# A four-layer sequence backbone: real-input Fourier mixing, residual additions kept as a stored difference, and the short convolution moved from TensorE to GpSimd

## What was changed

- Fourier branch. The projection writes the branch with tokens on the partitions (the activations are the stationary operand, the weights move) and VectorE adds the bias row; it stores `vd`, 512 values a token, with no channel transform. The first step makes only the 64 real numbers that a real input of 64 samples needs, for two time phases at once, in 32 matmuls where there were 64. The second step makes frequencies 0 to 32 of 64, real and imaginary parts; ScalarE copies them to SBUF; then TensorE applies the channel transform, the mirrored frequencies with a negated weight, and VectorE multiplies by the gate, the mirrored ones with reversed strides. The loads of the last stage are issued by GpSimd's queue in the convolution stage.
- Residual. In an even layer only one block (the first latent one) is loaded and added in the output product. The other eight are stored as `dx`, the gated output alone. The odd projection loads x and `dx`, VectorE adds them in two halves per block, and the sum is stored to `xres`; the normalisation of the next block comes later in each block. `hand_over` does not wait for stores of x any more.
- Attention. GpSimd makes the three-tap convolution and its gate, six operations on 128x512 values for each channel block. The score matmuls add the mask to the two outer key tiles only, and the middle one has a matmul of its own.

```diff
-        def hand_over():
+        def hand_over(end=False):
             for e in engines:
                 for name, s in B.sems.items():
-                    if s.n and not name.startswith("ld_win"):
+                    if s.n and (end or not name.startswith(("ld_win", "st_x"))):
                         e.wait_ge(None if B.counting else (s, s.n))
...
+            if early(l):
+                for k in (2, 1):
+                    sp.wait_ge(at("xso", l - 1, NB - k) if l % 2 else at("xst", l - 1, NB - k))
+            if l % 2 and j >= 3:
+                sp.wait_ge(at("xsp", l, j - 2))
+            sp.e.dma_start(out=X[j % 2][:, :, :nt], in_=(xres if l - l % 2 != layers[0] else xin_d)[:, :, t0:t0 + nt]
                            ).then_inc(*inc("ld_x%d" % (j % 2), "x", l, j, by=16))
...
+                        if kind == "b":
+                            for c in range(KC):
+                                i = pe.e.matmul(bank(2 + t % 4), hT[j % 2][:, c, ci * 128:(ci + 1) * 128],
+                                                Win[:, c, 1536:2048], start=c == 0, stop=c == KC - 1)
+                        else:
+                            i = lin(bank(2 + t % 4), Win, m, hT[j % 2], nt)
                         i.then_inc(*inc("pe_done", "mm", l, t))
...
-                        if g >= 16:
-                            for n in tiles(j)[g - 16:g - 15]:
-                                k = n - tiles(j)[0]
-                                for h in range(2):
-                                    pe.wait_ge(at("ev", l, j, "b", 2 * h))
-                                    pe.wait_ge(at("ev", l, j, "b", 2 * h + 1))
-                                    if n:
-                                        pe.wait_ge(at("pqe", l, n - 1, h))
-                                    for g2 in range(2):
-                                        i = pe.e.matmul(bank(6 + h)[:, g2 * 256:(g2 + 1) * 256],
-                                                        bvT[j % 2][:, 2 * h + g2, k * 128:(k + 1) * 128],
-                                                        fwc[:, 2 * h + g2], start=True, stop=True)
-                                    i.then_inc(*inc("pe_done", "pq", l, n, h))
...
-                        elif kind == "b":
-                            if j >= 2:
-                                act.wait_ge(at("pq", l, tiles(j - 2)[-1], 1))
-                            act.e.activation(bvT[j % 2][:, ci, :nt], p, AF.Identity, bias=bW(m, stx)).then_inc(
-                                *inc("act_done", "ev", l, j, "b", ci))
...
+                        if kind == "b":
+                            n = tiles(j)[ci]
+                            dve.wait_ge(at("mm", l, t))
+                            dve.wait_ge(at("brow", l, stx))
+                            if n >= 4:
+                                dve.wait_ge(at("vd", l, n - 4))
+                            dve.e.tensor_tensor(vo[n % 4], bank(2 + t % 4), brow[:, stx], ALU.add).then_inc(
+                                *inc("dve_done", "ev", l, j, "b", ci))
...
-            zsrc = pqd[0:NTX].rearrange("n (a t) w -> (n a) t w", a=2).rearrange("a (m r) w -> a r m w", r=8)
+            zsrc = vd[0:NTX].rearrange("n (a q t) w -> (n a) q t w", a=2, q=2)
...
-            S1 = [[range(max(0, NR * (16 * k + g - 8)), min(64, NR * (16 * k + g - 7))) for g in range(16)]
+            S1 = [[range(max(0, NR * (16 * k + g - 8)), min(32, NR * (16 * k + g - 7))) for g in range(16)]
...
-                        sp.e.dma_start(out=sT[0:2 * N1, n - 3:n + 1, :], in_=A1[n // 4 % 2][0:2 * N1]).then_inc(
-                            *inc("st_t%d" % (n // 4 % 2), "sT", l, n // 4, by=16))
-                    if n % 8 == 7 and n // 8 + 2 < 8:
+                        for q in range(2):
+                            sp.e.dma_start(out=sT[32 * q + n - 3:32 * q + n + 1].rearrange("t r e -> r t e"),
+                                           in_=A1[n // 4 % 2][q * N1:(q + 1) * N1]).then_inc(
+                                *inc("st_t%d%d" % (n // 4 % 2, q), "sT", l, n // 4, q, by=16))
...
-                for jk in range(N1 // 8):
+            def pool_second():
+                pool.wait_ge(at("cv", l, NS - 1, 15))
+                for n in range(8):
+                    for q in range(2):
+                        pool.wait_ge(at("sT", l, n, q))
+                for k in range(2):
                     for c in range(2):
-                        sp.e.dma_start(out=A2[c * 64:(c + 1) * 64, 8 * jk:8 * jk + 8, :],
-                                       in_=sT[c * N1 + 8 * jk:c * N1 + 8 * jk + 8].rearrange("k t e -> t k e")).then_inc(
-                            *inc("back%d%d" % (jk, c), "A2", l, jk, c, by=16))
-                    if jk == 0:
-                        sp.e.dma_start(out=f2, in_=f2_d).then_inc(*inc("ld_f2", "f2", l, by=16))
+                        pool.e.dma_start(out=A2[c * 64:(c + 1) * 64, k * H // 2:(k + 1) * H // 2, :],
+                                         in_=sT[:, c * H + k * H // 2:c * H + (k + 1) * H // 2, :]).then_inc(
+                            *inc("ld_A2%d%d" % (k, c), "A2", l, k, c, by=16))
+                    if k == 0:
+                        pool.e.dma_start(out=f2, in_=f2_d).then_inc(*inc("ld_f2", "f2", l, by=16))
+                pool.e.dma_start(out=gB, in_=sB).then_inc(*inc("ld_gBf", "gB", l, by=16))
+                pool.e.dma_start(out=vc, in_=vd[NTX:NTILES].rearrange("n p w -> p n w")).then_inc(
+                    *inc("ld_vc", "vc", l, by=16))
...
+                if add:
+                    dve.e.scalar_tensor_tensor(xb[:, m, :nt], bank(banks[m % len(banks)])[:, :nt],
+                                               modc[l][:, 16 + m, stx:stx + 1], xb[:, m, :nt], ALU.mult,
+                                               ALU.add).then_inc(*inc("dve_done", "res", l, key, m))
+                else:
+                    dve.e.tensor_scalar(xb[:, m, :nt], bank(banks[m % len(banks)])[:, :nt],
+                                        modc[l][:, 16 + m, stx:stx + 1], None, ALU.mult, ALU.bypass).then_inc(
+                        *inc("dve_done", "res", l, key, m))
...
+            YG = [("e", e, min(4, H + 1 - e)) for e in range(0, H + 1, 4)] + [("c", 0, 0)]
+            CG = [("d", e, min(8, H + 1 - e)) for e in range(0, H + 1, 8)] + [
+                ("m", e, min(8, H - e)) for e in range(1, H, 8)] + [("c", 0, 0)]
...
-                    sp.e.dma_start(out=xres[:, :, p0:p0 + pn], in_=X[q % 2][:, :, :pn]).then_inc(
-                        *inc("st_x%d" % (q % 2), "xso", l, q - 2, by=16))
-                    if q < NB:
+                    sp.e.dma_start(out=(xres if q - 2 == F else dx)[:, :, p0:p0 + pn], in_=X[q % 2][:, :, :pn]
+                                   ).then_inc(*inc("st_x%d" % (q % 2), "xso", l, q - 2, by=16))
+                if q == F:
+                    if q >= 2:
                         sp.wait_ge(at("xso", l, q - 2))
-                        if q - 2 == F:
-                            sp.wait_ge(at("hT", nl, 0, KC - 1))
-                if q < NB:
                     sp.e.dma_start(out=X[q % 2][:, :, :nt], in_=(xres if l != layers[0] else xin_d)[:, :, t0:t0 + nt]
                                    ).then_inc(*inc("ld_x%d" % (q % 2), "xd", l, q, by=16))
+                if q < NB:
+                    if q == 0:
+                        sp.wait_ge(at("s2", l, 3, NY - 1))
                     sp.e.dma_start(out=mixA[q % 2][:, :, :nt], in_=sC[:, :, t0:t0 + nt]).then_inc(
                         *inc("ld_mix%d" % (q % 2), "mixA", l, q, by=16))
...
+            def pe_second(g):
+                for i_, (kind, e, k) in enumerate(YG):
+                    n = g * NY + i_
+                    if n >= 4:
+                        pe.wait_ge(at("yv", l, (n - 4) // NY, (n - 4) % NY))
+                    if kind == "e":
+                        for x in range(k):
+                            i = pe.e.matmul(bank(n % 4)[:, x * 128:(x + 1) * 128],
+                                            A2[:, (e + x) % H, g * 128:(g + 1) * 128], f2[:, e + x, :],
+                                            start=True, stop=True)
+                    else:
+                        pe.wait_ge(at("vc", l))
+                        pe.wait_ge(at("dftc"))
+                        for q in range(2):
+                            for n_ in range(NTC):
+                                i = pe.e.matmul(bank(n % 4)[:, q * LC:(q + 1) * LC], vc[:, n_, g * 128:(g + 1) * 128],
+                                                dftc[:, q, n_, :], start=n_ == 0, stop=n_ == NTC - 1)
+                    i.then_inc(*inc("pe_done", "s2", l, g, i_))
+            def pe_channels(g):
+                pe.wait_ge(at("yv", l, g, NY - 1))
+                pe.wait_ge(at("fwc", l, 1))
+                for i_, (kind, e, k) in enumerate(CG):
+                    n = g * NG + i_
+                    if n >= 4:
+                        pe.wait_ge(at("yb", l, (n - 4) // NG, (n - 4) % NG))
```

(130 more changed lines are left out.)

271 lines of the change are left out of this document (126 added, 145 removed).

## The computation

```python
def _fourier_mix(v, fw):                      # v: (b, l, 512), 4 groups of 128
    vg = v.reshape(b, l, B_GROUPS, B_GROUP_DIM).astype(jnp.float32)
    f = jnp.fft.fftn(vg, axes=(1, 3), norm='ortho').real.astype(v.dtype)
    return jnp.einsum('blgd,gde->blge', f, fw).reshape(b, l, B_WIDTH)

def _even_mix(h, ...):
    a_val, a_glu, a_gate, b_val, b_gate = _split(h @ w_in, [512] * 5)
    u = a_val * jax.nn.sigmoid(a_glu)
    u = jax.nn.silu(_layernorm(_dwconv(u, a_conv_w) + a_conv_b, a_ln_g, a_ln_b))   # 31 taps
    y_a = (u @ a_pw_w + a_pw_b) * jax.nn.silu(a_gate)
    y_b = _fourier_mix(b_val, b_fw) * jax.nn.silu(b_gate)
    return jnp.concatenate([y_a, y_b], axis=-1) @ w_out

def _odd_out(cb, cc, cx, cg, att, ag, c_conv_w, w_out):
    y_c = cb * _dwconv(cc * cx, c_conv_w) * jax.nn.silu(cg)                        # 3 taps
    y_d = att * jax.nn.silu(ag)     # windowed attention, 8 heads, sink, context keys
    return jnp.concatenate([y_c, y_d], axis=-1) @ w_out

# every layer: x = x + gate * mix(rmsnorm(x, g) * (1 + scale) + shift)
```

## The kernel as it stood

| what | value |
|---|---|
| time, median of 3 runs | 3899.73 us (3803.32 to 4028.58) |
| the profiled execution's own time | 3810.91 us |
| its span, slowest core | 3809.3 us (cores 3776.4 to 3809.3) |
| busy TensorE, VectorE, ScalarE, GpSimd | 3004.8 (79%), 1816.1 (48%), 1633.4 (43%), 667.6 (18%) us |
| moved by DMA | 498.10 MB |
| granted TensorE clock, mean of the core | 0.912 |
| share of the chain that ended last: TensorE, DMA, VectorE | 57%, 12%, 8% |

### One profiled run, no edit

One profiled execution on the slowest core, in us unless ns is written; L12 is line 12 of the kernel. 1 busy time (PEld: TensorE's weight loads), 2 busy tenths in 40 slices (PEclk: granted clock), 3 DMA queues, 4 the chain that ended last, 5 costly groups with the idle time before them and its releaser, 6 DMA issues.

```text
span 3809.3 us, 52050 instructions; the slowest of 8 cores (3776.4 to 3809.3 us)
## 1 busy us (share of the span) xinstructions
PE 3004.8 (79%) x16957; PEld 1516.0 (40%) x17234; DVE 1816.1 (48%) x2580; ACT 1633.4 (43%) x2545; POOL 667.6 (18%) x625
## 2 busy tenths in 40 slices
PE   3999665385999978888879996635869999688886
PEld 2444542232444444344434455413334444344442
DVE  2343433232444447777733435323334454677773
ACT  2555564001333326555526556630013333477775
POOL 0101001002111212222201010000022222234434
PEclk9999897597999989999989998866889999899998
DMA  8433575867433244342373336767773331412332
GB/s 160 131 116 107 135 177 140 214 239 195 127 111 105 73 95 116 88 134 84 106 175 124 116 103 152 181 145 225 243 191 105 106 99 54 118 41 89 111 111 89
DMA packets 328804, 498.10 MB, mean 131 GB/s; under 512 B 62816, under 2 KB 171616, under 8 KB 328032
## 3 DMA queue, kind: packets, MB, share of 16 engines
q1 hardware_dynamic: 270112, 346.64, 29.9%
q0 software_dynamic: 58432, 148.13, 16.3%
HBM read 369.65 MB, written 166.20 MB: 141 GB/s over the span
## 4 chain that ended last, share of the span: by engine, by line
PE 57%; DMA 12%; DVE 8%; issue 7%; SPq 6%; ACT 5%; POOL 4%; another core or an unknown queue 0%; DVEq 0%; POOLq 0%; ACTq 0%
PE ps L397 28%; PE ps L1714 5%; PE ps L962 4%; PE ps L1681 3%; PE ps L1670 3%; SPq L709 3%; POOL arena L1198 3%; DMA xres<-X 3%; DMA arena<-sC 2%; PE ps L1652 2%; DVE taps_s L1837 2%; SPq L727 2%; PE ps L1653 2%; PE ps L328 2%; DVE arena L1847 1%
## 5 line engine op out<-in xcount | busy, mean ns | idle before, releaser
L397 PE MATMUL ps<-arena 128*128 128x512 bf16 (+1 forms) x6298 | 1381.9, 378 | 12.7 <-DVE fwc L585 3.8
L397 PEld LDWEIGHTS ps<-arena 128*128 128x128 bf16 x6432 | 639.1, 100 | 716.1 <-issue 57.2
L1809 ACT ACTIVATE arena<-ps 128x512 bf16<-128x512 f32 x640 | 377.6, 597 | 287.2 <-PE ps L1670 269.8
L1837 DVE TENSOR_REDUCE taps_s<-ps 128x1 f32<-128x640 f32 (+2 forms) x528 | 413.3, 802 | 115.6 <-PE ps L1654 101.6
L962 PE MATMUL ps<-arena 128*128 128x512 bf16 (+1 forms) x1130 | 259.4, 393 | 75.2 <-DMA arena<-sC 69.5
L1670 PE MATMUL ps<-arena 128*128 128x512 bf16 x640 | 247.9, 387 | 78.2 <-DVE arena L1847 25.2
L1714 PE MATMUL ps<-arena 128*128 128x512 bf16 (+1 forms) x1068 | 235.5, 373 | 2.8 <-DVE arena L1822 0.6
L1652 PE MATMUL ps<-mask_s,identb_s 128*128 128x384 bf16 (+1 forms) x512 | 169.9, 332 | 63.9 <-DMA arena<-sD 31.2
L1084 ACT ACTIVATE arena<-X 128x4096 bf16<-128x4096 f32 x2 | 7.2, 3616 | 495.9 <-DVE X L972 495.9
L1681 PE MATMUL ps<-arena 128*128 128x512 bf16 x593 | 187.9, 385 | 34.6 <-DVE arena L1847 33.6
L813 PE MATMUL ps<-arena 128*128 128x256 bf16 (+1 forms) x1440 | 179.7, 279 | 43.8 <-DMA X<-pqd 24.8
(11 more groups left out here) (146 smaller groups left out, 3778.9 us busy)
## 6 DMA issues: line engine op xcount, KB each, us to landing
X<-xres SPq DMA_DIRECT2D x45, 2048.0 KB, 10.2
xres<-X SPq DMA_DIRECT2D x24, 2048.0 KB, 9.2
X<-xin SPq DMA_DIRECT2D x16, 2048.0 KB, 12.0
arena<-win POOLq DMA_DIRECT2D x10, 2048.0 KB, 24.8
pqd<-arena POOLq DMA_DIRECT2D x68, 256.0 KB, 2.5
sA<-arena POOLq DMA_DIRECT2D x32, 512.0 KB, 3.7
sB<-arena POOLq DMA_DIRECT2D x32, 512.0 KB, 3.8
X<-pqd SPq DMA_DIRECT2D x32, 512.0 KB, 9.5
```

Source lines behind the costliest of these rows:

```text
L397: i = pe.e.matmul(out[:, :nt], Win[:, c, m * 128:(m + 1) * 128], h[:, c, :nt], start=c == 0, stop=c == KC - 1)
L1809: act.e.activation(pT[s % 2][:, i, :], rbank("st", s, i), AF.Exp).then_inc(*inc("act_done", "P", l, s, i))
L1837: dve.e.reduce_max(acc[g % 2][:, h:h + 1], unit(g, h)[0], AX.X, negate=True).then_inc(*inc("dve_done", "mx", l, g, h))
```

## Forecast, written ahead of the run

It took transfers to bound the stretch before the even output product, x traffic around that product, and TensorE the even projection and attention. Sum: 3809 - 60 - 100 - 32 - 30 - 40 + 20 = 3567 us; predicted 3570, between 3470 and 3680.

## On the chip

Change in run time: +4.4%.

| kernel | median us (range) | runs |
|---|---|---|
| before | 3851.53 (3799.07 to 4028.58) | 4 |
| changed | 3981.34 (3943.15 to 4056.88) | 4 |

The ratio of the changed kernel to the kernel before is 1.044, 95% interval 1.029 to 1.060: slower by about 4%, where 6% faster was forecast.

A forecast was written before the change was run, and what follows sets the result against it.

The forecast's parts named there:

- just fits: Attention: GpSimd's 7 us of convolution plus 4 us old work fit a 14.8 us step; 20 us gained per layer, 40 in all.
- strongest way to the other side: Attention: GpSimd's chain ahead of each gate product stretches all 66 steps by 7 us, about 4050 us; chance of slower 0.03.
- The size of the convolution: Attention: GpSimd's six operations per channel block, at 1157 ns as for its product with the gate, make 7 us.
- The odd projections: Odd projections: two VectorE additions per block and later normalised input, against an earlier start; 10 us slower per layer, 20 in all.
- The output product: Even layers' output product: without x loads for eight of nine blocks, about 148 us for 198; 100 us gained in all.
- The convolution stage and the front: Even layers: front gains 30 us per layer, 60 in all; convolution stage gains 15 per layer, 30 in all.
- The projection of the even layers: Even projection: 136 small matmuls fewer, 20 us busy per layer, a few more for the bias row; 32 us gained in all.

## Review

### Why the prediction was wrong

**The main cause.** The short convolution on GpSimd, 9.0 us for each of 68 channel blocks, was put into a loop that every tile step of attention goes through: gate product, output matmul, score matmul, exponential, GpSimd's second selection, the convolution, the next gate product. With nothing but that convolution put back on TensorE and VectorE, the kernel took 3743 to 3760 us where the changed one took 3943 and more, 0.984 of the kernel before. With all of it left on GpSimd and only moved ahead of the two selections in GpSimd's list, core 0's span fell from 3930.8 to 3758.0 us and the attention stages from 593 and 682 to 542 and 580 us (554 and 562 before the change). GpSimd was busy 383 of 460 us in the middle of layer 1's attention then, and 368 of 497 before the move. So it was not the engine, nor its busy time, but the place in its list. The move alone shows that, in one run of 3768 us; with two more small edits on top the kernel took 3757 and 3758 us.

**The step of the prediction that failed.** It set 7 us of convolution beside 4 us of old work against a step of 14.8 us, said that it "just fits", and booked 20 us of gain for each attention stage. That compares an engine's busy time with the step's length. It takes for granted that the engine's idle time can be used, but GpSimd's idle time was waiting: 2 to 3 us of every step it waits for the second pair of exponentials, and those wait, over TensorE's list, for GpSimd's own last product. What counts is the way round: 1.1 + 9.0 + 1.2 us on GpSimd and 3.6 to 4.0 us through the other engines, 14.9 to 15.3 us in two steps read from the trace; most plain steps took 14.3, with 3.2 us through the others. Before, a step took 14.9 us, with TensorE busy nine tenths of it. At that length every further piece in that list is added whole: the zeroing (3.5 us) makes one step in four 19.7 us, and in the last layer the final scaling (9.8 us at once) makes another 25.9. In the last layer the scaling also holds back a block's store, and with it the load of x: VectorE waited 32.6 us for that in four waits, where it had been 2.4 us in one. Measured, the stages lost 39 and 120 us, where 20 us of gain was booked for each. With the zeroing split and the scaling made by VectorE between its maxima, the last stage took 596 us for 682, with the convolution still where it was.

The prediction did name this as its strongest way to the other side, that the chain on GpSimd stands ahead of each gate product. But it gave it 3 in 100 and sized it as if all steps grew by the whole 7 us (4050 us). It came out between. In the middle of layer 1 plain steps did not grow at all (14.3 us), the steps with one more piece did. At the start of the stage, where no output product stands between the tiles yet, plain steps grew too: GpSimd's products with the gate started 12.4 to 13.5 us apart before, and 14.3 to 15.3 us after.

**The size of the convolution.** All six operations were priced at the 1157 ns of a two-input product. The three multiplications by a tap, with one input in bf16 and the output in f32, take 1563 ns each on 128x512, the additions 1268 ns; with the waits it is 9.0 us, not 7. The Trainium skill, "GPSIMD Engine Reference", section "Engine selection", puts elementwise work on VectorE, with GpSimd about two times slower for two inputs and near line rate for one. For two inputs the trace agrees roughly: VectorE made the product with the gate in 683 ns and GpSimd takes 1163 ns. For one input it does not: the one-input operation is the slowest of the six.

**TensorE's clock.** A lost clock was no term of the sum. The granted clock was 1.00 before the 5.45 us wait for the gate product. TensorE did nothing between 1666 and 1671 us. Between 1671 and 1676 us the granted clock was 0.68 on the mean, so part of these 5 us ran at the lower of its two levels (1.2 GHz) and part at the higher (2.4 GHz), and from 1676 on it was 1.00 again. Over the middle of layer 1's attention it was 0.92 where it was 0.99, and in layer 3's stage 0.85 where it was 0.98. So a wait like this costs more than its length. The Trainium skill, "TensorE: Matmul & The Clock Gate", section "What's actually happening", says that the throttled state is the default and activity releases it. The trace agrees: the clock was low behind the wait and full again once TensorE worked.

**The odd projections.** The prediction booked 10 us for each, for two additions a block; they lost 52 and 50. An addition itself takes 2.29 us. What was missed is that VectorE runs its list in order, and the first addition of the stage waits 41.0 us for its 1 MB load, issued behind the weights and x. TensorE waits 34.4 us behind it, and the first block takes 97 for 69 us. Each other block is about 3 us longer, with TensorE waiting at its end, on the transposes. With the addition back in the even layers, the normalisation at its old place and everything else as changed, the projections took 475 and 450 us and the kernel 3882 to 3898 us: the other blocks were back at 51 to 53 us, but the first still took 85. So 36 and 38 us belong to the stored difference, and the 16 and 12 that are left go with a wait for the load of x at the start of the stage (45.7 us on ScalarE, where it was 30.5), whose cause was not looked into.

**The output product.** 100 us were booked, 31 measured (162 and 165 to 150 and 146 us). The length was read too high: each of the two stretches of 198 us held 30 us that were not the product but its end and the handing over, and TensorE's 130 busy us in 162 left only 32 us to win. It won 12 and 19 of them. That the product comes near TensorE's time without the loads of x was right for most of it: in layer 0 TensorE was busy in all of the first 89 us, at a granted clock of 1.00. Then it stood still once, for 28 us, where the kernel before had waited 30.4 us in six waits:

```profile
PE ps L989 <- DMA arena<-sC: 28.1, 1, 28.1
```

This is the one latent block that is still loaded. Its 2 MB load of x and, right behind it, its load of the convolution branch were issued at 787 us, when a store issued at 779 us had landed, where the other blocks issue theirs without that wait. The next stage's first weights were issued at 786 us, and the transfers were nearly saturated from 784 to 813 us (share 0.92). The prediction put this block at nothing; which of these loads costs most was not taken apart.

**The convolution stage and the front.** 90 us were booked for both layers together, 59 measured, but at the other place. The stage with the first step shortened by 26 and 27 us. The front nearly kept its length, 126 and 123 us in layer 0. TensorE no longer waits 59 us there for the loads of the Fourier branch, but it waits 48.6 us at once for the layer normalisation's output, which DMA regroups. The 32 transfers of that regrouping were issued over 69 us where it had been 34, and the new early loads were issued in the same time, 6 us behind their start. That the loads slow the regrouping is what this suggests; no run here takes them apart:

```profile
PE ps L816 <- DMA arena<-arena: 60.7, 2, 48.6
```

**The projection of the even layers.** 32 us were booked, 7 measured. The removed group showed 20.4 us busy, but its spans overlap. At the pace of the others, 49 matmuls of 512 columns in 10.74 us, 136 of half the columns are 136 x 0.11 = 15 us, and the 16 matmuls for the bias row give 3.5 us back (an estimate). Layer 0 won 8 us. In layer 2 the stage starts 10 us earlier behind attention, and TensorE waits 29.2 us at its start for the norm of x, where it waited 14.7.

**What was right.** The even layers did get faster, by 97 us with the gaps left out, where 222 us were booked: the first step of the transform and the output product won, the front did not. Without the convolution on GpSimd the kernel is faster than before by 1.6%.

### What to carry to other kernels

Before work goes to an engine with idle time, follow what that idle time waits for. If the wait comes back to the same engine's last result, the engine is in a loop, and once the loop is the longest way round a step, all work put into it lengthens every turn, however idle the engine looks. In-order lists make the place of an operation as dear as the operation: filler work belongs right behind the result that others wait for, and ahead of the operation that waits for them. The same holds for an addition that waits for a load: it must not stand ahead of the evacuation that frees TensorE's banks, above all at the start of a stage, where the weights are loaded too. And one block that is treated unlike the others needs its loads issued as early as theirs: here TensorE stood still for 28 us at the one block that still loads x.

### What the runs showed of the hardware that was not expected

- One input was dearer than two on GpSimd: 1563 ns for a 128x512 bf16 tile times a column to f32, 1268 ns for the sum of two f32 tiles, 1163 ns for the product of f32 and bf16 to bf16. A fill of 8 partitions by 4096 bf16 took 3505 ns on GpSimd and 3472 ns on VectorE.
- No slowing of the operations of other engines by GpSimd's work was seen in attention: VectorE's maximum over 128x640 took 822 ns before and after, ScalarE's exponential 597 ns, with GpSimd busy 359 instead of 127 of 460 us.
- Cores 6 and 7 of the profiled run of the changed kernel ran the first projection at a granted clock of 0.81, which is neither of the two levels, with TensorE busy throughout; their neighbours had 1.00. The cause was not looked into, and no comparison of stages above rests on those cores. Core 0 and then core 6, 270 us each, TensorE busy with hardly a gap in both, and 1295 matmuls begun against 1065:

```profile
100.00:370.00 270.00, 268.25 (x1295) 123.35 (x1294) 113.28 (x151) 125.23 (x133) 27.20 (x45) 1.00 0.35 108
...
100.00:370.00 270.00, 270.00 (x1065) 112.60 (x1063) 100.54 (x128) 105.30 (x108) 21.87 (x37) 0.81 0.31 94
```
